# Reordered splits, adds and waits around the second attention and at both ends of a fused two-block transformer kernel

### What is the reference?

```python
h = rms_norm(x, norm_attn[l]) * (1.0 + sc1) + sh1
qa, ka, va, qb, ckv, qi, ki, wi = jnp.split(h @ w_in[l], SPLIT_POINTS, axis=-1)
...
out_a = swa_attention(qa, ka, va, attn_sinks[l], rel_a)
out_b = dsa_attention(qb, ckv, w_uk[l], w_uv[l], qi, ki, wi, rel_b)
mix = jnp.concatenate([out_a, out_b], axis=-1) @ w_out[l]
x = x + g1 * mix

h = rms_norm(x, norm_ffn[l]) * (1.0 + sc2) + sh2
x = x + g2 * conv_ffn(h, w_up[l], conv_w[l], conv_b[l], w_down[l])
...
return rms_norm(x, norm_final)
```

### Which lines change?

The arithmetic stays. What moves is this. At the start, the vectors of gains are transposed in two parts: the first as soon as 11 small loads and the rope rows are in, the others between slabs of the first product; the mean of squares and its root stand ahead of the first splits, and the table for Silu comes after the `h` parts. In the norms before and after the second attention, the last add, its squares and their sums go in halves, and stand ahead of the split of the last slab, which comes after the root. In the attention, VectorE's `mix_low` stands ahead of `softmax`, the norm of the key latent is put two stages later, evicts stand ahead of a split, and the four products of keys and values are evicted one by one. At the end, the adds of the last product stand ahead of the last three splits, the load of the root's table ahead of them too, and ScalarE scales half of the last output tile.

```diff
@@ scalar, start
-            split(1)
             act.wait_ge(x_meaned, 1)
             act.activation(x_ms[:, :], x_ms[:, :], ACT.Sqrt, ...).then_inc(std_ready, 1)
-            split(RING - 1)
+            split(3)
+            for j in range(KD // 2):
+                h_part(j)
+                if j == 1 or j >= 3:
+                    split(1)
             act.wait_ge(vec_ready, 1)
             act.activation(silu_c[:, :], vec[:, V_C:V_C + KD], ACT.Silu).then_inc(csilu_ready, 1)
-            for j in range(KD // 2):
-                h_part(j)
-                if j >= 3:
-                    split(1)
@@ scalar, norms
+            def square_last():
+                lasts.step()
+                act.wait_ge(sq_added, sq_adds.value(2))
+                act.wait_ge(half_added, lasts.value())
+                act.activation(tmp[1][:, 0:2, :], xT[:, 12:14, :], ACT.Square).then_inc(half_squared, 1)
+                by = macros.total() - 1
+                act.wait_ge(acc_taken[by % 2], by // 2 + 2)
+                act.activation(tmp[1][:, 2:4, :], xT[:, 14:16, :], ACT.Square).then_inc(sq_ready, 1)
...
-            for m in range(4):
-                split_to(OUT_AT + (20, 21, 29, 36)[m])
+            for m in range(3):
+                split_to(OUT_AT + (20, 21, 29)[m])
                 square_added(m)
+            split_to(OUT_AT + 35)
+            square_last()
             sq_adds.step(2)
             root()
+            split(1)
...
-            for m in range(4):
-                split_to(MIX_AT + 16 + min(9 + 4 * m, 20))
+            for m in range(3):
+                split_to(MIX_AT + 16 + 9 + 4 * m)
                 square_added(m)
+            split_to(MIX_AT + 16 + 19)
+            square_last()
             sq_adds.step(2)
             root()
+            split(1)
@@ scalar, attention
-                if s == 50:
-                    for n in range(2):
-                        evict(1, (kb[:, 4 * n:4 * n + 4, :], lambda a: a[:, :, :]))
-                if s == 52:
-                    for n in range(2):
-                        evict(1, (vb_tok[:, n, :], lambda a: flat(a[:, :, :])))
+                if s in (49, 50):
+                    n = s - 49
+                    kv_evict(n, kb[:, 4 * n:4 * n + 4, :], lambda a: a[:, :, :])
+                if s in (51, 52):
+                    n = s - 51
+                    kv_evict(n, vb_tok[:, n, :], lambda a: flat(a[:, :, :]))
...
-                if s == LAT_AT + 2:
+                if s == LAT_AT + 4:
                     act.wait_ge(lat_norm, lats.value())
                     act.activation(lat_hi[:, :, :], c_norm[:, :, :], ACT.Copy).then_inc(lat_hi_ready, 1)
+                product_out(s)
                 split_to(IN2_AT + s + 4)
-                product_out(s)
@@ scalar, end
-            split_to(FF_AT + 24 * FBLOCKS)
+            split_to(FF_AT + 24 * FBLOCKS - 3)
+            sqrt_table()
             macros.step(4)
-            sqrt_table()
             for m in range(3):
+                split_to(FF_AT + 24 * FBLOCKS - (2, 0, 0)[m])
                 square_added(m)
...
+            act.wait_ge(fin_turned, 4)
+            act.activation(y_tok[3][:, 0, :], ..., ACT.Copy, scale=x_inv[:, 0:1]).then_inc(y_scaled[3], 1)
@@ vector, attention and its norms
-                        if s == ATT_SCORES[kind][p]:
-                            softmax(kind, p)
-                for kind in range(2):
-                    for p in range(TILES):
                         if s == ATT_SCORES[kind][p] + ATT_OUT:
                             mix_low(kind, p)
+                for kind in range(2):
+                    for p in range(TILES):
+                        if s == ATT_SCORES[kind][p]:
+                            softmax(kind, p)
...
-            for m in range(4):
+            for m in range(3):
                 split_to(MIX_AT + 16 + 8 + 4 * m)
                 add_product(4, 4 * m, scale=2)
...
+            split_to(MIX_AT + 16 + 19)
+            add_last(4, scale=2)
@@ vector, end
-            split_to(FF_AT + 24 * FBLOCKS)
             dve.wait_ge(f_lo_ready, FBLOCKS)
             for m in range(4):
-                add_product(2, 4 * m, scale=5)
+                split_to(FF_AT + 24 * FBLOCKS - (3, 1, 0, 0)[m])
+                if m < 3:
+                    add_product(2, 4 * m, scale=5)
+                else:
+                    add_last(2, scale=5)
@@ tensor
-            pe.wait_ge(vec_in, 16 * N_VEC)
+            pe.wait_ge(vec0_in, 16 * N_VEC0)
             pe.wait_ge(rope_rows_in, 16 * 12)
-            for r, n in enumerate((P, P, P, V_ROWS - 3 * P)):
-                last = pe.transpose(side[:, 0, r * P:r * P + n], rows[r][0:n, :], ident[0:n, 0:n])
-            last.then_inc(vec_turned, 1)
+            pe.transpose(side[:, 0, 0:P], rows[0][:, :], ident).then_inc(vec_turned, 1)
...
+                if len(buffers) > 1:
+                    lasts.step()
+                    pe.wait_ge(half_squared, lasts.value())
+                    sum_squares(2, rms_sum, buffers[-1], False, False)
+                    pe.wait_ge(sq_ready, squares.value())
+                    sum_squares(2, rms_sum, buffers[-1][:, 2:4, :], False, True).then_inc(sq_summed, 1)
...
                 stage(at)
-                stage(at + 1)
...
                 for n in range(2):
+                    if n == 1:
+                        stage(at + 1)
                     s = set_free()
                     for r in range(2):
                         last = sets(n, r, s, *w[r])
                         if n == 1:
                             last.then_inc(slab_used, 1)
+                    if n == 0:
+                        last.then_inc(kv_made, 1)
```

More of the change, by code:

```diff
@@ L58 @@
 PROJ = COL_KW // P
-N_VEC = 17
+N_VEC0, N_VEC1 = 11, 6
 RING = 4
@@ L367, in two_block_kernel @@
         acc_taken = [sem(f"acc_taken{s}") for s in range(2)]
-        ident_in, table_in, vec_in, rel_in, pos_in, bias_in, bias_out, sinks_in = map(sem, (
-            "ident_in", "table_in", "vec_in", "rel_in", "pos_in", "bias_in", "bias_out", "sinks_in"))
+        ident_in, table_in, vec0_in, vec_in, rel_in, pos_in, bias_in, bias_out, sinks_in = map(sem, (
+            "ident_in", "table_in", "vec0_in", "vec_in", "rel_in", "pos_in", "bias_in", "bias_out", "sinks_in"))
         lines_out = sem("lines_out")
@@ L377, in two_block_kernel @@
         sq_added = sem("sq_added")
+        half_added, half_squared = map(sem, ("half_added", "half_squared"))
         sq_ready, sq_summed, std_ready, norm_ready, h_hi_ready, h_lo_ready = map(sem, (
@@ L390, in two_block_kernel @@
                 "m_exp", "m_prob_ready", "m_turned", "m_turned_in", "m_pv", "m_out_ready", "m_mix_hi", "mix_lo"))
-        side_done, side_taken = map(sem, ("side_done", "side_taken"))
+        side_done, side_taken, kv_made = map(sem, ("side_done", "side_taken", "kv_made"))
         idx_dots, idx_relu, idx_added = map(sem, ("idx_dots", "idx_relu", "idx_added"))
@@ L592, in _ @@
             for m in range(4):
-                sp.wait_ge(y_scaled[m], 1)
+                sp.wait_ge(y_scaled[m], 2 if m == 3 else 1)
                 sp.dma_start(out_v[:, :, m * 512:(m + 1) * 512], y_tok[m][:, :, :]).then_inc(y_stored, 16)
@@ L652, in _ @@
             for r, at, n, v in vec_src:
-                act.dma_start(rows[r][at:at + n, :], v.rearrange("(r c) -> r c", c=P)).then_inc(vec_in, 16)
+                act.dma_start(rows[r][at:at + n, :], v.rearrange("(r c) -> r c", c=P)).then_inc(vec0_in, 16)
             def sqrt_table():
@@ L671, in square_added @@
                 square(m, tmp[min(m, 1)])
+            lasts = Count()
+            def square_last():
[6 more added lines that the diff above has]
+                act.activation(tmp[1][:, 2:4, :], xT[:, 14:16, :], ACT.Square).then_inc(sq_ready, 1)
             def root():
@@ L952, in evict, with kv_evict @@
                 taken(last)
+            first_sets = Count()
+            def kv_evict(n, o, x):
+                if n == 0:
+                    first_sets.step()
+                    done.step(1)
+                    act.wait_ge(kv_made, first_sets.value())
+                    taken(act.activation(o, x(acc[macros.slot(2)]), ACT.Copy))
+                else:
+                    evict(1, (o, x))
             def group(t0, n=4):
@@ L1092, in _ @@
             act.activation(y_tok[0][:, :, :], side[:, :, :], ACT.Copy).then_inc(y_copied, 1)
-            square_added(3)
+            square_last()
             act.wait_ge(fin_turned, 2)
@@ L1103, in _ @@
             last.then_inc(y_scaled[2], 1)
+            act.wait_ge(fin_turned, 4)
+            act.activation(y_tok[3][:, 0, :], acc_banks[(macros.total() + 1) % 2][:, 0, :], ACT.Copy, scale=x_inv[:, 0:1]).then_inc(y_scaled[3], 1)
         @block.vector
@@ L1170, in _ @@
             for m in range(4):
+                if m == 3:
+                    dve.wait_ge(x_squared, 4)
+                    dve.tensor_reduce(x_ms[:, :], x_sq[:, :, :], AX.X, ALU.add).then_inc(x_meaned, 1)
```

(72 more changed lines are left out.)

### What does the profiler show before the change?

How to read it: one execution, slowest core, us unless ns; L and a number is a source line. 1 busy time by engine, 2 the same in 40 slices (tenths; PEclk the granted TensorE clock), 3 DMA queues, 4 the chain that set the end, 5 groups by cost and what they waited for, 6 DMA issues and landing times.

```text
span 2159.3 us, 41599 instructions
## 1 busy us (share of the span) xinstructions
PE 2099.5 (97%) x17882; PEld 2061.0 (95%) x17882; DVE 1577.0 (73%) x2030; ACT 1035.7 (48%) x1358; POOL 15.4 (1%) x23
## 2 busy tenths in 40 slices
PE   7999999999999999999999899989999999999997
PEld 7999999999999999999899798989999999999997
DVE  7998787688588877687756577688766666766665
ACT  5444443444455466654457546544434444444443
POOL 1000000000000000000000000000000000000000
PEclk9999999999999999989999999999999999999998
DMA  7897887789575777567653653658765666566663
GB/s 245 274 350 265 292 298 270 256 285 333 199 265 153 256 270 247 168 239 261 218 161 110 173 169 118 214 195 303 274 215 186 195 194 191 184 205 194 195 195 99
DMA packets 248462, 481.13 MB, mean 223 GB/s; under 512 B 26315, under 2 KB 59703, under 8 KB 248279
## 3 DMA queue, kind: packets, MB, share of 16 engines
q1 hardware_dynamic: 247519, 478.26, 66.6%
q0 software_dynamic: 528, 0.15, 0.0%
q10 hardware_dynamic: 232, 0.06, 0.0%
HBM read 476.27 MB, written 8.44 MB: 224 GB/s over the span
## 4 chain that ended last, share of the span: by engine, by line
PE 86%; DVE 6%; ACT 3%; issue 3%; DMA 2%; SPq 0%; DVEq 0%; ACTq 0%
PE acc L1820 80%; PE side L1820 3%; PE sums L1820 2%; DVE w_lo L1147 1%; DMA mod_raw<-in_w_mod 1%; ACT w_hi L632 1%; DVE mod_acc L1135 1%; ACT prob L1002 1%; PE sums L2049 1%; DMA vec_rows<-in_conv_b 0%; DVE prob L1590 0%; DVE prob L1588 0%; DVE a_max L1488 0%; DVE csum L1286 0%; DVE xT L1258 0%
## 5 line engine op out<-in xcount | busy, mean ns | idle before, releaser
L1147 DVE TENSOR_TENSOR w_lo<-raw,w_hi 128x1024 fp32r<-128x1024 f32 x681 | 831.3, 1228 | 453.3 <-ACT w_hi L632 451.8
L632 ACT ACTIVATE w_hi<-raw 128x1024 fp32r<-128x1024 f32 x681 | 719.1, 1060 | 870.4 <-PE acc L1820 801.5
L1820 PE MATMUL acc<-h_hi,w_hi 128*128 128x256 f32 x3600 | 861.3, 281 | 16.9 <-issue 12.4
L1820 PE MATMUL acc<-h_lo,w_hi 128*128 128x256 f32 x3600 | 854.1, 279 | 0.0
L1820 PEld LDWEIGHTS acc<-h_hi,w_hi 128*128 128x128 f32 x3600 | 682.4, 190 | 29.2 <-issue 22.7
L1820 PEld LDWEIGHTS acc<-h_lo,w_hi 128*128 128x128 f32 x3600 | 683.1, 190 | 0.3 <-issue 0.2
L1820 PE MATMUL acc<-h_hi,w_lo 128*128 128x256 f32 x3600 | 491.5, 279 | 0.0
L1820 PEld LDWEIGHTS acc<-h_hi,w_lo 128*128 128x128 f32 x3600 | 450.7, 190 | 0.0
L1135 DVE SCALAR_TENSOR_TENSOR mod_acc<-mod_raw,silu_c,mod_acc 128x1024 f32<-128x1024 f32 x180 | 230.1, 1278 | 8.0 <-DMA mod_raw<-in_w_mod 7.9
L1820 PE MATMUL acc<-f_hi,w_hi 128*128 128x256 f32 x704 | 165.7, 278 | 4.0 <-DVE xT L1262 4.0
L1820 PE MATMUL acc<-f_lo,w_hi 128*128 128x256 f32 x704 | 165.4, 278 | 0.0
(11 more groups left out here) (326 smaller groups left out, 2187.5 us busy)
## 6 DMA issues: line engine op xcount, KB each, us to landing
mod_raw<-in_w_mod SPq DMA_DIRECT2D x192, 512.0 KB, 5.9
raw<-in_w_up SPq DMA_DIRECT2D x176, 512.0 KB, 4.2
raw<-in_a_w_in SPq DMA_DIRECT2D x128, 512.0 KB, 4.7
raw<-in_w_down SPq DMA_DIRECT2D x88, 512.0 KB, 4.3
raw<-in_a_w_out SPq DMA_DIRECT2D x64, 512.0 KB, 5.1
raw<-in_w_in SPq DMA_DIRECT2D x52, 512.0 KB, 3.5
raw<-in_b_w_in SPq DMA_DIRECT2D x40, 512.0 KB, 4.3
raw<-in_a_w_group SPq DMA_DIRECT2D x32, 512.0 KB, 5.0
```

The costliest lines, as they stand in the source:

```text
L632: last = act.activation(w_hi[s][:, :], raw[s][:, :], ACT.Copy)
L1147: last = dve.tensor_tensor(w_lo[s][:, :], raw[s][:, :], f32(w_hi[s][:, :]), ALU.subtract)
L1820: return pe.matmul(o, lhsT, rhs, start=start, stop=stop, skip_group_check=True)
```

### What were the times without the change?

| | |
|---|---|
| time, median of 3 | 2156.88 us |
| profiled execution | 2161.35 us |
| its span | 2159.3 us |
| PE busy | 2099.5 us (97%) |
| PEld busy | 2061.0 us (95%) |
| DVE busy | 1577.0 us (73%) |
| ACT busy | 1035.7 us (48%) |
| HBM | 224 GB/s over the span |

### What happened to the run time?

The changed kernel takes 2129.48 us (median of 4, 2128.6 to 2132.6); the kernel before took 2160.5 us beside it (median of 4, 2155.45 to 2167.46).

A forecast was written before the change was run, and what follows sets the result against it. TensorE, busy 2099.5 of 2159.3 us, was taken as the bound. Gains of 2.8 + 3.7 + 3.0 + 5 + 5.5 = 20.0 us gave 2136.9 us; with the weight-stream doubt it said 2138 us, range 2131 to 2147.

The forecast's parts named there:

- a doubt: Ahead of the first norm: the weight stream may not keep up with an earlier TensorE; 2136.9 us became 2138.
- TensorE is the bound, and only its idle time can be won: Whole kernel: TensorE busy 2099.5 of 2159.3 us, matmuls untouched, so only 60 us of idle time can be won.
- The start gives 2.8 us: Start: the 3.1 us wait for gain vectors goes; the chain through mean and root becomes the limit; 2.8 us.
- The norms give 3.0 and 3.7 us: Norms before and behind the attention: 3.0 and 3.7 us; behind it, splits off the chain 2.3, halves 1.4.
- The end gives 5.5 us: End: the 4.0 us wait for xT goes; with shared last tile and the lower clock after it, 5.5 us.
- The attention gives 5 us of about 9: Attention: waits for h_lo, vb_tok, kb and prob addressed, some turning into softmax waits; 5 us of about 9.
- The weight stream may take back a few microseconds: On the chain ahead of the first norm: weights may not keep up with an earlier TensorE, costing a few us.

### Why was the prediction wrong in size and right in direction?

The main cause of the 31 us is the idle time of TensorE (PE): 59.8 us before, 37.4 us after. The prediction forecast 20 us of gain, less 1 us for a doubt. Half of the gain comes from the second attention, where it forecast 5 us. With the edits of the attention alone the kernel ran at 0.9917 of the time before (some 18 us), and with all others alone at 0.9923 (some 17 us). The start, the order in the norms and the end were not run one by one; what they gave is read from the lengths of their stretches, between the same instructions, in profiled executions.

- *TensorE is the bound, and only its idle time can be won.* Right for the most part. 22.4 us of idle time went, of 31 us. The other 8.6 us are busy time: PE spent less of it at the lower clock, with a mean granted clock of 0.991 instead of 0.982, and lost 6.9 us in the feed-forward part to slower matmuls at full clock. In a second profile of the changed kernel 24.1 us of idle time and 6.5 us of busy time had gone, at 0.985. The trace shows matmuls of 256 columns 0.213 us apart at 1.2 GHz and 0.113 us at 2.4 GHz. The Trainium skill lists these two levels of PE's clock ("TensorE: Matmul & The Clock Gate", Part 1, What's actually happening), and the trace agrees.
- *The start gives 2.8 us.* The first product began 3.1 us earlier, at 18.60 instead of 21.67 us, but its first matmuls also ran at the low clock. By the hundredth slab split 1.6 to 2.4 us of it were left. About right.
- *The norms give 3.0 and 3.7 us, 2.3 us by taking splits off the chain and 1.4 us by working in halves.* They gave 4.2 and 2.5 us in one profile and 4.1 and 3.1 us in the other, measured between the same splits. That the sum is close to the predicted 6.7 us is in part luck: the norm ahead of the attention, where its edits were absent, took from 51.9 to 55.6 us in four profiles. The waits for squares of 3.0 and 3.4 us are gone. The order took 2.2 us off each, as forecast. With the add, squares and sums in one piece again PE waits 2.1 us more, but the kernel took 2126.27 us against 2131.33 us for the halves beside it, and the norms take the same time within 0.6 us. A gain from the halves is not shown.
- *The end gives 5.5 us.* It gave 5.9 us. The add no longer waits for the last split, and the 4.0 us gap and the low clock behind it are gone. How much each gave was not run apart.
- *The attention gives 5 us of about 9, since some waits turn into waits for the softmax.* This is the step that failed, in both of its factors. PE's waits there were 13.7 us, not 9: the prediction counted none of a 2.2 us wait that the profile put under "issue", and summed the others low. After, 1.9 us are left, so that 11.8 us went and not 5. No wait turned into one for the softmax. With nothing but VectorE's subtraction for the attention's output (`mix_low`) put ahead of its softmax, a round of the attention became 8.34 us long instead of 9.39 us, and the stretch of rounds 57.5 us instead of 63.7 us. The softmax had room: it starts 0.3 us later, behind one subtraction of 0.4 us, and PE uses its result in a later round. With the evicts (ScalarE's copies of finished products out of PSUM) alone put ahead of splits, and those of keys and values done one by one, the stretch of index tiles, keys and values fell from 78.6 to 70.7 us, more than its 6.2 us of gaps; the clock no longer dropped there. Together these are 14.1 us of the profile. Moving the norm of the key latent showed no gain: its stretch took 49.6 us with the edits of the attention alone, and 49.2 us before. In the whole time the two runs gained 1 and 6 us, each known to some 6 us only, and the edits of the attention together 18 us; the difference stays open. That ScalarE and VectorE work off their queues strictly in order is stated by the Trainium skill ("TensorE: Matmul & The Clock Gate", Architectural detail). The trace agrees: the subtraction that PE waited for stood behind 3.2 us of softmax that PE did not wait for.
- *The weight stream may take back a few microseconds.* It did not: among the waits of PE in the changed kernel none is put down to a weight slab. The longest of the four under "issue" (13.2 us in all), 5.2 us behind the norm, ends as the first parts of `h` are ready; the last slab split ahead of it had been ready for 3.7 us.

What the prediction did not foresee is that the untouched parts differ by almost as much as the miss of 8.5 us. In the first profiled execution the middle was 7.7 us shorter and the feed-forward part 6.9 us longer than before. A second profile of the same changed kernel had them at 743.9 and 689.3 us, within 1.1 us of those before the change. They cancel in the sum, and no part of the change is needed for them. What chooses between them was not tried.

With the second profile, whose untouched parts are alike, the account closes. The changed kernel is 30.6 us shorter: 2.4 us at the start, 7.2 us in the norms, 13.8 us in the attention, 6.0 us at the end and 1.0 us in the untouched middle. Of the 10.6 us beyond the forecast 20.0 us, 8.8 us are the attention's.

The prediction with the attention at its measured 14.1 us instead of 5, and no doubt taken off, would have been a gain of 29.1 us: 2128 us from the 2156.88 us that it started from, 2131 us from the 2160.5 us that the kernel before took beside the changed one. 2129.48 us was measured.

### What carries over to other kernels?

Where one engine is busy 97% of the time, list all its gaps, those under "issue" too, and look in the timeline for what each one waited for. Here the gaps behind an in-order queue went entirely once the short instruction that the busy engine needs was put ahead of long ones that nobody needs yet; look in the trace whether the displaced work has slack before discounting such a gap. Take what a gap costs from start to start of the matmuls around it: a listed 0.77 us cost 0.93 us here. An edit of 5 us in 2160 us is judged from the length of its own stretch between two fixed instructions, in more than one profile, since the whole time differs by more from one execution to the next: the kernel before took from 2156.93 to 2172.59 us in 20 executions.

### What did the runs show of the hardware?

In these traces a stream of matmuls of 256 columns, each with its weight load, has two cadences at full granted clock: 113.3 ns or 117.8 ns from one start to the next. It keeps one for long stretches. In one execution of the changed kernel some 200 us of the feed-forward part ran at 117.8 ns, and the 140 slab splits behind the norm took 391.8 us; in another, at 113.3 ns, they took 384.9 us. Both cadences occur in every profile, of the kernel before too: between 400 and 420 us all have 113.3 ns, between 580 and 600 us all have 117.8 ns. In the former execution the stream changed to the quick one at about 1590 us, while 32 matmuls of one column (1587.1 to 1600.3 us) came between the others.

At the low clock the starts are 0.213 us apart, as at the beginning of the first product of the changed kernel (start us, us):

```profile
18.95 0.41 PE L1875 MATMUL acc<-h_lo,w_hi 128*128 128x256 f32 x1
19.16 0.41 PE L1875 MATMUL acc<-h_hi,w_hi 128*128 128x256 f32 x1
19.37 0.41 PE L1875 MATMUL acc<-h_lo,w_hi 128*128 128x256 f32 x1
```

The Trainium skill ("TensorE: Matmul & The Clock Gate", Wait — 56ns, not 53.3ns?) has the columns over 1.2 GHz for the distance at the low clock, an estimate of 213.3 ns for 256 columns, and the trace agrees. It has columns over 2.4 GHz plus some 2.5 ns at the high clock, 109.2 ns as an estimate from that page; the trace shows 113.3 or 117.8 ns, and the measurement decides.

How long PE stays at the low clock differs between executions of one kernel: the mean granted clock was 0.991, 0.986, 0.985 and 0.986 in the four runs of the changed kernel, and their times (2130.32, 2128.64, 2132.6 and 2128.6 us) don't follow it.
